# Value and gate projections of a two-block transformer by seven block products in place of eight

## The edit

The product of a 256 x 1024 matrix (the rows) and a 1024 x 512 tile is cut in two along each dimension, which makes eight block products of 128 rows, 512 deep, 256 columns. The change makes seven of them from sums of blocks (the scheme of Strassen and Winograd). GpSimd makes the sums: four of blocks of the rows, once; for each tile four of blocks of the weights, two of them written over the tile in the ring, and one of the bias row. TensorE makes seven products of 4 matmuls with 256 columns moving, into three banks and a half in place of two. VectorE puts the four quarters of the result together with nine additions of 256 columns (`rows_combined`). The semaphore `sums_ready` orders TensorE behind GpSimd, and GpSimd waits for the products that still read a block before it writes over it.

```diff
--- before.py
+++ after.py
@@ -117,7 +117,7 @@
 VROWS = (116, 62, 93, 64)
 N_VEC = 23
 
-PLAN1 = [("hT", 2), ("mod", 1), ("modc", 1), ("q", 4), ("hTb", 2), ("vec", 1), ("rel", 3), ("f", 4), ("v", 4), ("g", 4), ("unused", UNUSED), ("nq", 4), ("adasum", 1),
+PLAN1 = [("hT", 2), ("mod", 1), ("modc", 1), ("q", 4), ("hTb", 2), ("vec", 1), ("rel", 3), ("f", 4), ("v", 8), ("g", 8), ("unused", UNUSED), ("nq", 4), ("adasum", 1),
          ("kvc", 2), ("ks", 1), ("vs", 2), ("kw", 1), ("vw", 2), ("gateT", 1), ("part", 2), ("KT", 4), ("gate", 1), ("hid", 2), ("att", 4),
          ("kcmp", 1), ("vcmp", 1), ("hg", 3 * HEADS + 4), ("OHT", 3),
          ("nsa", 6 * HEADS + 7), ("br", 8),
@@ -288,7 +288,9 @@
                 return (J("in2", 1), J("in2", 3), J("in2", 5), J("qa"), J("in2b", 1))[i]
             if name in ("gate", "cw1"):
                 return J({"gate": "gateT", "cw1": "part"}[name], i)
-            if name in ("q", "f", "v", "g", "nq", "kvc", "br", "wout2"):
+            if name in ("v", "g"):
+                return J(name, 4 * i + 3)
+            if name in ("q", "f", "nq", "kvc", "br", "wout2"):
                 return J({"wout2": "y2"}.get(name, name), 2 * i + 1)
             if name == "wout":
                 return J("y", 2 + i)
@@ -328,6 +330,8 @@
         xn = v3(arena(6), TT)
         Q, F, L, B, E = (v3(arena(i), HEADS) for i in range(5))
         V, G = v3(arena(5), TT), v3(arena(6), TT)
+        HS_ = [v3(arena(8)[:, 512 * i:512 * i + 512], 4) for i in range(4)]
+        WT2, WT3 = v3(arena(2)[:, 0:1024], 4), v3(arena(2)[:, 1024:2048], 4)
         NQ = v3(arena(8), HEADS)
         kvc = v3(arena(9)[:, 0:1024], 4)
         ks = v3(arena(9)[:, 1024:1536], 2)
@@ -865,6 +869,37 @@
                 .then_inc(S("rel_spread"), 1)
             all_out(pool, "rel", 3)
             load(relrow.rearrange("h (r i) n -> (h r) i n", i=8), relsb.unsqueeze(1).to_broadcast([P, 8, 2 * T]), "rel_stored")
+
+            def summed_up(dst, a, b, op):
+                nc.gpsimd.tensor_tensor(dst, a, b, op).then_inc(S("sums_ready"), 1)
+
+            for j in range(4):
+                is_out(pool, jH(j))
+            summed_up(HS_[0], hT[:, 0:4, P:T], hT[:, 4:8, P:T], ALU.add)
+            pool.wait_ge(S("sums_ready"), 1)
+            summed_up(HS_[1], HS_[0], hT[:, 0:4, 0:P], ALU.subtract)
+            summed_up(HS_[2], hT[:, 0:4, 0:P], hT[:, 0:4, P:T], ALU.subtract)
+            pool.wait_ge(S("sums_ready"), 2)
+            summed_up(HS_[3], hT[:, 4:8, 0:P], HS_[1], ALU.subtract)
+            lo, hi = slice(0, 256), slice(256, 512)
+            for m, name in enumerate(("v", "v", "g", "g")):
+                n, i = [n for n, t in enumerate(w) if t[0] == name][m % 2], m % 2
+                wt, row = slot(n, (8, 512)), brow[:, m % 3 * 512:m % 3 * 512 + 512]
+                before = (("v", 0), ("v", 4), ("g", 0))[m - 1] if m else None
+                pool.wait_ge(loaded[n % RING], load_count(n))
+                if before:
+                    is_full(pool, J(before[0], before[1] + 1))
+                summed_up(WT3, wt[:, 4:8, hi], wt[:, 0:4, hi], ALU.subtract)
+                summed_up(wt[:, 0:4, hi], wt[:, 0:4, hi], wt[:, 0:4, lo], ALU.subtract)
+                pool.wait_ge(S("sums_ready"), 6 + 5 * m)
+                if before:
+                    is_full(pool, J(before[0], before[1] + 2))
+                summed_up(WT2, wt[:, 4:8, hi], wt[:, 0:4, hi], ALU.subtract)
+                pool.wait_ge(bloaded[m % 3], 16 * (m // 3 + 1))
+                summed_up(row[:, hi], row[:, hi], row[:, lo], ALU.subtract)
+                pool.wait_ge(S("sums_ready"), 7 + 5 * m)
+                is_full(pool, J(name, 4 * i))
+                summed_up(wt[:, 4:8, lo], WT2, wt[:, 4:8, lo], ALU.subtract)
             pool.wait_ge(S("rel_stored"), 16)
 
             for i in range(UNUSED):
@@ -886,7 +921,7 @@
             def heads_root(i):
                 rsqrt(st[:, 150 + 4 * i:154 + 4 * i], st[:, 150 + 4 * i:154 + 4 * i])
 
-            all_out(pool, "v", 4)
+            all_out(pool, "v", 8)
             is_out(pool, J("vs", 1))
             is_out(pool, J("vw", 1))
             for h in range(HEADS):
@@ -1108,7 +1143,7 @@
             for j in range(4):
                 chunks("f", j, F, ACT.Sigmoid, 8)
             for i in range(4):
-                is_out(act, J("g", i))
+                is_out(act, J("g", 4 * (i // 2) + 3))
                 gi = G[:, i % 2, (i // 2) * 512:(i // 2) * 512 + 512]
                 ins = nc.scalar.activation(gi, gi, ACT.Sigmoid)
             ins.then_inc(S("gates_ready"), 1)
@@ -1704,12 +1739,31 @@
                 n = tile("f")
                 for c in range(2):
                     chunk_pair("f", 2 * i + c, slot(n, (8, 512)), 256 * c, hT)
-            for name in ("v", "g"):
-                for i in range(2):
-                    n = tile(name)
-                    for t in range(TT):
-                        ins, j = token_half(name, 2 * i + t, slot(n, (8, 512)), 0, 512, hT, t)
-                        fills(ins, j)
+            def seventh(j, half, src, wt):
+
+                for k in range(4):
+                    ins = mm(bank(j)[:, 256 * half:256 * half + 256], src[:, k, :], wt[:, k, :], k == 0, k == 3)
+                return ins
+
+            lo, hi = slice(0, 256), slice(256, 512)
+            for m, name in enumerate(("v", "v", "g", "g")):
+                wt, i = slot(tile(name), (8, 512)), m % 2
+                j = job(name, 4 * i)
+                seventh(j, 0, hT[:, 0:4, 0:P], wt[:, 0:4, lo])
+                fills(seventh(j, 1, hT[:, 4:8, 0:P], wt[:, 4:8, lo]), j)
+                j = job(name, 4 * i + 1)
+                pe.wait_ge(S("sums_ready"), 4)
+                seventh(j, 0, HS_[3], wt[:, 4:8, hi])
+                pe.wait_ge(S("sums_ready"), 5 + 5 * m)
+                fills(seventh(j, 1, HS_[2], WT3), j)
+                j = job(name, 4 * i + 2)
+                pe.wait_ge(S("sums_ready"), 6 + 5 * m)
+                seventh(j, 0, HS_[0], wt[:, 0:4, hi])
+                pe.wait_ge(S("sums_ready"), 7 + 5 * m)
+                fills(seventh(j, 1, HS_[1], WT2), j)
+                j = job(name, 4 * i + 3)
+                pe.wait_ge(S("sums_ready"), 9 + 5 * m)
+                fills(seventh(j, 0, hT[:, 4:8, P:T], wt[:, 4:8, lo]), j)
             turn[0] += UNUSED
             for i in range(2):
                 n = tile("nq")
@@ -2898,9 +2952,31 @@
                     carried(tt(dst(t), bank(j, c), brow[:, o + 512 - c:o + 512], ALU.add), j)
                     dve.sem_inc(S("bias_added"), 1)
 
+            def rows_combined(m, name, i, dst):
+
+                row, b = brow[:, m % 3 * 512:m % 3 * 512 + 512], [J(name, 4 * i + q) for q in range(4)]
+                q11, q12, q21, q22 = (dst[:, t, 512 * i + 256 * c:512 * i + 256 * c + 256] for t in range(TT) for c in range(2))
+                p1, p2, p3, p7, p5, p6, p4 = (bank(b[q // 2])[:, q % 2 * 256:q % 2 * 256 + 256] for q in range(7))
+                dve.wait_ge(bloaded[m % 3], 16 * (m // 3 + 1))
+                is_full(dve, b[0])
+                link(tt(q21, p1, row[:, 0:256], ALU.add))
+                frees(tt(q11, p2, q21, ALU.add), b[0])
+                dve.wait_ge(S("sums_ready"), 8 + 5 * m)
+                is_full(dve, b[2])
+                tt(q22, p5, row[:, 256:512], ALU.add)
+                carried(tt(q21, p6, q21, ALU.add), b[2])
+                dve.sem_inc(S("bias_added"), 2)
+                is_full(dve, b[1])
+                link(tt(q22, q22, q21, ALU.add))
+                tt(q12, p3, q22, ALU.add)
+                tt(q22, p7, q22, ALU.add)
+                carried(tt(q21, p7, q21, ALU.add), b[1])
+                is_full(dve, b[3])
+                carried(tt(q21, q21, p4, ALU.subtract), b[3])
+
             for name, dst in (("v", V), ("g", G)):
                 for i in range(2):
-                    rows_added(name, i, lambda t: dst[:, t, i * 512:i * 512 + 512], lambda t: (name, 2 * i + t))
+                    rows_combined({"v": 0, "g": 2}[name] + i, name, i, dst)
                     if name == "g" and i == 1:
                         say(nc.vector.memset(mod2, 0.0), "mod_cleared")
                     ada_tile({"v": 3, "g": 5}[name] + i)
```

## The program it belongs to

```python
def first_block(x, c, ada_w, ada_b, w_in, b_in, ...):
        mod = c_act @ ada_w[l] + ada_b[l]
        sh1, sc1, g1, sh2, sc2, g2 = jnp.split(mod, 6, axis=-1)

        h = _layer_norm(x) * (1 + sc1[:, None]) + sh1[:, None]
        proj = h @ w_in[l] + b_in[l]
        (hq, hf, hi, hg, nq, kc, vc, ks, vs, kw, vw, ngate, mg_h, mg_n) = jnp.split(proj, split_idx, axis=-1)
        o_h = _hgrn2(hq.reshape(...), hf.reshape(...), hi.reshape(...), lb_all[l])
        o_h = (_rms_norm(o_h) * hg_norm_w[l].reshape(HG_HEADS, HG_DV)
               * jax.nn.sigmoid(hg.reshape(B, T, HG_HEADS, HG_DV))).reshape(B, T, HG_HEADS * HG_DV)
        ...
```

## The kernel as it stood

| | us |
|---|---|
| median of 3 runs | 1604.97 |
| lowest and highest | 1602.26, 1605.57 |
| profiled execution, its own time | 1597.79 |
| profiled execution, its span | 1596.0 |
| TensorE busy in the span | 1314.5 (82%) |
| VectorE busy | 460.2 (29%) |
| ScalarE busy | 281.6 (18%) |
| GpSimd busy | 136.1 (9%) |

### One profiled run, no edit

One profiled execution on the slowest core, in us unless ns is written; L12 is line 12 of the kernel. 1 busy time (PEld: TensorE's weight loads), 2 busy tenths in 40 slices (PEclk: granted clock), 3 DMA queues, 4 the chain that ended last, 5 costly groups with the idle time before them and its releaser, 6 DMA issues.

```text
span 1596.0 us, 27111 instructions
## 1 busy us (share of the span) xinstructions
PE 1314.5 (82%) x11670; PEld 736.9 (46%) x11670; DVE 460.2 (29%) x978; ACT 281.6 (18%) x629; POOL 136.1 (9%) x290
## 2 busy tenths in 40 slices
PE   7999999999999777877877699888895756765675
PEld 5856887778553322322322288687431212221221
DVE  2266156421653222222222334653500000000001
ACT  0201225540121011101101214341211101101001
POOL 4000012000000000000000005122200000000000
PEclk9999999999999989998888899999997787778878
DMA  9899574224489999999999790310999999999997
GB/s 325 307 387 381 162 281 148 99 83 168 164 317 428 428 427 427 428 427 430 429 428 427 289 342 4 109 45 19 418 395 429 428 428 427 428 429 429 427 427 305
DMA packets 92934, 513.99 MB, mean 322 GB/s; under 512 B 10745, under 2 KB 23338, under 8 KB 68018
## 3 DMA queue, kind: packets, MB, share of 16 engines
q1 hardware_dynamic: 87746, 502.84, 77.9%
q0 software_dynamic: 3392, 9.26, 1.6%
q10 hardware_dynamic: 1712, 0.66, 0.2%
HBM read 507.84 MB, written 3.15 MB: 320 GB/s over the span
## 4 chain that ended last, share of the span: by engine, by line
PE 53%; DMA 42%; DVE 2%; issue 2%; ACT 1%; SPq 1%; POOL 0%; DVEq 0%; ACTq 0%
PE ps L1558 41%; DMA ring<-in_exp_w 19%; DMA arena<-in_w_e_down 16%; DMA ring<-in_w_e_up 5%; PE ps L2368 5%; PE ps L1663 2%; PE ps L1865 1%; DMA ring<-in_ada_w 1%; PE ps L2140 1%; PE ps L1816 0%; SPq L677 0%; PE ps L1812 0%; DVE stats L2793 0%; PE ps L2630 0%; PE ps L2381 0%
## 5 line engine op out<-in xcount | busy, mean ns | idle before, releaser
L1558 PE MATMUL ps<-ring,arena 128*32 128x512 f32 (+4 forms) x1844 | 261.1, 637 | 89.1 <-DMA ring<-in_exp_w 86.6
L1558 PE MATMUL ps<-ring,hTs 128*32 128x512 f32 (+2 forms) x992 | 211.7, 624 | 38.0 <-DMA ring<-in_w_e_up 24.5
L1558 PE MATMUL ps<-hTs,ring 128*128 128x256 f32 (+1 forms) x992 | 215.5, 381 | 0.0
L1558 PEld LDWEIGHTS ps<-ring,arena 128*32 128x32 f32 (+1 forms) x1844 | 79.9, 126 | 252.8 <-issue 168.0
L1558 PEld LDWEIGHTS ps<-hTs,ring 128*128 128x128 f32 (+1 forms) x992 | 182.4, 188 | 30.0 <-issue 5.0
L1558 PE MATMUL ps<-arena,vv 128*32 128x512 f32 (+1 forms) x464 | 79.8, 814 | 88.2 <-DMA arena<-in_w_e_down 83.8
L1558 PEld LDWEIGHTS ps<-ring,hTs 128*32 128x32 f32 (+1 forms) x992 | 75.6, 135 | 145.9 <-issue 96.7
L3200 DVE COPY hTs<-ps 64x512 f32<-64x512 f32 x32 | 22.2, 693 | 257.5 <-PE ps L1558 257.5
L1558 PE MATMUL ps<-arena,hTs 128*32 128x512 f32 x480 | 92.3, 620 | 0.0
L1274 ACT COPY arena<-ps 128x512 f32<-128x512 f32 x32 | 18.8, 586 | 385.9 <-PE ps L2118 385.9
L1558 PEld LDWEIGHTS ps<-arena,vv 128*32 128x32 f32 (+1 forms) x464 | 15.8, 133 | 135.1 <-DMA arena<-in_w_e_down 92.7
(11 more groups left out here) (479 smaller groups left out, 1515.9 us busy)
## 6 DMA issues: line engine op xcount, KB each, us to landing
ring<-in_exp_w SPq DMA_DIRECT2D x91, 2048.0 KB, 21.8
arena<-in_w_e_down SPq DMA_DIRECT2D x27, 2048.0 KB, 25.7
ring<-in_w_e_gate SPq DMA_DIRECT2D x24, 2048.0 KB, 30.6
ring<-in_w_e_up SPq DMA_DIRECT2D x24, 2048.0 KB, 38.3
ring<-in_w_in SPq DMA_DIRECT2D x20, 2048.0 KB, 15.5
ring<-in_ada_w SPq DMA_DIRECT2D x8, 2048.0 KB, 15.7
arena<-in_w_e_up SPq DMA_DIRECT2D x8, 2048.0 KB, 34.4
arena<-in_w_e_gate SPq DMA_DIRECT2D x8, 2048.0 KB, 33.9
```

The lines of the kernel that those rows point to most:

```text
L1558: return nc.tensor.matmul(o, lhsT, rhs, start=start, stop=stop)
```

## Timing with the edit

Change in run time: +1.1%.

The changed kernel takes 1621.18 us (four runs, 1620.18 to 1623.03) where the kernel before takes 1604.18 (four runs): 17.0 us slower, a ratio of 1.011 with a 95% interval of 1.0098 to 1.0123. The forecast was 1599.4, in 1596.5 to 1605.0. The profiled execution of the kernel before took 1597.79 us, less than each of its four timed runs (1602.26 to 1605.57), so the two traces lie further apart at their ends than the medians do; what follows compares them in the stretch from the first value product to the first query product.

What follows compares the result with a forecast made beforehand. The prediction took TensorE to bound the kernel in the value and gate products, with the DMA only a little ahead. Its sum was 1604.97 - 6.0 (shorter products) + 0.4 = 1599.4 us, range 1596.5 to 1605.0.

Steps and rivals of the forecast that it cites:

- The saving on TensorE: Value and gate products: seven block products a tile take 49.1 us for four tiles, 6.0 us less.
- The gain reaches the end: After the products: work is chained to TensorE and expert loads wait for slots it frees, so 1604.97 becomes 1599.4 us.
- GpSimd keeps up: Beside the value and gate products: sums take 1.8 to 2.7 us each, 8 to 12 us a tile, and fit.
- VectorE keeps up, with at most 0.5 us at the handover: Each tile: nine additions, some 3.5 us for 1.4, fit beside a 6.0 us ada tile in 12.3 us.
- The strongest way to slower: GpSimd and VectorE hold each other up, GpSimd needs 17 us a tile, TensorE waits 4 to 5; about 1616; slower 0.12.

## Afterwards

### Why the prediction was wrong

**The main cause.** GpSimd's sums hold up VectorE, and with four of the eight PSUM banks taken by a tile TensorE feels it: it can't begin a product before VectorE has read what its bank held. A multiply-add of VectorE took 0.75 us alone and 2.7 beside a sum of 1024 columns. So an ada tile (the eight instructions by which VectorE sums a tile of `ada_w`) took up to 18.5 us in place of 6.0, the first addition that reads the value products came at 117.7 us in place of 98.3, and TensorE stood 7.48 + 11.93 = 19.4 us. With GpSimd's sums left out the multiply-adds all took 0.75 us, TensorE waited 0.99, and the stretch from the first value product to the first query product took 49.5 us, where it takes 70.5 in the changed kernel and took 54.9 before.

**The account.** 224 instructions of TensorE in 48.5 us, waits of 19.4, and 2.4 more at the lower clock after the first wait (6.03 us for 16 instructions that take 3.62) make 70.3 of the 70.5 us. Against 54.9 the stretch is 15.6 longer. After the second wait, 128 instructions of the queries took 29.65 us and 27.86 with the sums left out: 1.8 more. Together 17.4; the runs show 17.0. The loss is carried on: the 404 matmul instructions in a row behind the first block's experts start at 941.2 us in place of 922.3, 18.9 us later. Behind that point the trace of the changed kernel takes 6.3 us more than the trace before, which the stretch doesn't explain; each is one execution, and that of the kernel before was shorter than its timed runs.

**The saving on TensorE: right.** The forecast was 49.1 us for the seven products of all four tiles, 6.0 less than before. With the sums left out, where TensorE runs through all of them in a row, they took 48.5.

**The gain reaches the end: right, as far as shown.** With four of VectorE's ada tiles left out the kernel with seven products took 1596.05 us against 1603.46, ratio 0.9957 (0.9944 to 0.9969). Its stretch was 5.4 us shorter, and the 404 instructions behind the experts started 4.1 us earlier (918.3 us for 922.3). Part of the vector work is missing there and the values are not the reference's.

**GpSimd keeps up: right.** The forecast was 1.8 to 2.7 us a sum; most took 2.35 to 2.6, and the longest 2.83 beside VectorE, a little over the range. TensorE didn't wait for a sum in the changed kernel.

**VectorE keeps up, with at most 0.5 us at the handover: wrong, and this step decided.** The forecast added up VectorE's instructions at their durations in a trace where GpSimd had nothing to do in this part. Its own new work was sized well enough: nine additions of 0.42 us, 3.8 us a tile (3.5 forecast). What was missed are the old instructions, which the change doesn't touch: the eight scalings of the forget gate went from 2.67 to 11.03 us, an ada tile from 6.0 to 18.5. Nor did the forecast count the banks, of which a tile takes four in place of two. In place of 0.5 us at the handover TensorE waited 11.93 there, and 7.48 before the third tile. Even without the sums the handover costs 0.99 us: with eight banks for values and eight for gates the first query product needs the bank of the last gate tile's second job, which VectorE frees late in its nine additions.

**The strongest way to slower was named, but its mechanism was half right.** It said that the two engines hold each other up, and gave 1616 at a chance of 0.12 for all of slower. It put the delay on GpSimd (sums of 4 us, TensorE waiting at each of four tiles). It was VectorE that lost most: a multiply-add beside a sum took 3.6 times as long (2.7 for 0.75), a sum at most 1.2 times (2.83 for 2.35). TensorE waited for banks, twice, and never for a sum.

**Which instructions wait.** VectorE's additions with one operand in PSUM took 0.42 us, beside sums or not. In the changed kernel one runs within a sum:

```profile
133.71 2.42 POOL L874 TENSOR_TENSOR arena<-ring 128x1024 f32<-128x1024 f32 x1
...
134.29 0.41 DVE L2972 TENSOR_TENSOR arena<-ps,arena 128x256 f32<-128x256 f32 x1
```

With both operands in SBUF one took 0.42 us alone and 2.53 beside a sum, in the kernel with four ada tiles left out:

```profile
102.32 2.53 DVE L2973 TENSOR_TENSOR arena<-arena 128x256 f32<-128x256 f32 x1 [0.16 <-DVE arena L2970]
...
135.68 0.42 DVE L2973 TENSOR_TENSOR arena<-arena 128x256 f32<-128x256 f32 x1 [0.16 <-DVE arena L2970]
```

The multiply-adds (two SBUF tensors) and the scalings (one SBUF tensor, SBUF out) wait too. A memset, which reads nothing, took 0.48 us within a sum (at 106.60 in the same kernel, the sum from 105.39 to 107.75). With each sum cut into instructions of 256 columns no multiply-add took more than 1.10 us, and the kernel took 1608.9 us, against 1621.2 with the long ones: the wait is for one instruction, not a share of a rate. The Trainium skill, SBUF — State Buffer, section "Who interferes with whom", has this as a rule: a VectorE instruction with two SBUF inputs contends with a GpSimd instruction that reads SBUF, and so does one in a 2-port mode, which `tensor_scalar` can enter; the shared ports are an exclusive lock, and the engine that comes second is blocked for the whole instruction of the other. The traces agree with it in what is slowed (2.7 for 0.75, 2.53 for 0.42, and 1.4 in the mean for 0.41 for the scalings) and what is not (0.42 with an operand in PSUM). A blocked multiply-add took 2.75 us and not 0.75 + 2.35 = 3.10, so a part of it still overlaps with the sum. That the scalings run in a 2-port mode no row shows.

**Why the banks matter.** A kernel with the eight products of before and as many sums by GpSimd, which nobody read, had VectorE's first addition 17 us later than before, and TensorE didn't wait at all; it took 1604.06 us against 1601.35, ratio 1.0011 (1.0002 to 1.0021). Two banks a tile let TensorE run through all four tiles; with four banks a tile it stops behind the second. The change took the reserve away and made the delay at once. The second wait, of 11.93 us, has one more condition, which the change left as it was. The banks are taken in turn, and five turns stay unused between the gates and the queries (`UNUSED` in the first hunk of the diff). With them the first query product needs the bank of the last gate tile's second job, which VectorE freed at 157.3 us. With no turn unused it would need the bank of the first gate tile's first job, freed by this addition:

```profile
144.73 0.42 DVE L2963 TENSOR_TENSOR arena<-ps,arena 128x256 f32<-128x256 f32 x1
```

TensorE's last gate product ended at 145.5 us. So by an estimate from this trace nearly all of the 11.93 us would go. That was not run.

**What stays open.** No run has the sums, all of VectorE's work and no collision, so the full gain of seven products in a kernel with the reference's output isn't shown. Nor is it tried whether fewer unused turns before the queries, fewer banks a tile or another order on VectorE would bring it. The kernel with eight products and unread sums lost 0.3 to 3.4 us though TensorE did not wait in the stretch; where is not shown.

### What to carry to other kernels

Before work goes to an idle GpSimd, list what VectorE does at that time and price each instruction that reads SBUF and no PSUM at up to one whole GpSimd instruction more (here 0.75 us became 2.7); instructions with an operand in PSUM, and a memset, kept their time. Then count how far the engine on the path can run ahead of VectorE, in banks: with VectorE's first addition 17 us late TensorE lost nothing at two banks a tile; with it 19 us late, at four banks a tile, it waited 19.4 us. Shorter GpSimd instructions make each wait shorter (1.1 in place of 2.7), but they cost GpSimd more in all (four of 0.72 for one of 2.35), and then it may be the one that is late.

### What the runs showed of the hardware that was not expected

- A blocked multiply-add lasted as long as the GpSimd instruction beside it takes at its shortest, plus 0.4 us: 2.75 for one of 2.35, 1.10 for one of 0.72. GpSimd's own instruction grew by up to 0.5 (2.35 to 2.83, 0.72 to 1.2), so both lose, and VectorE, with the shorter instructions, loses far more of its rate.
- A wait of TensorE cost more than its length here. After 7.48 us of standing the granted clock was 0.55 from 119 to 124 us, and 16 instructions took 2.4 us more; after a wait of 2.40 us, in the kernel with each sum cut in four, 24 instructions took 7.11 us in place of 5.34.
- Values that are not the reference's can change the time of a much later stage: with the sums left out the kernel took 2638.0 us, though the stretch in question had become shorter, because the experts of the first block went by another path of the kernel, with all 256 rows. Such a run is to be read from its trace, at the place of the edit.
